# Sums of squares of 38 norms in a two-layer decoder trunk: five of eight channel blocks squared in f32 and added on VectorE, four products with ones instead of eight

## What was changed

All norms but the two n1 norms of the first pass, 38 of 40, are summed in another way. Channel blocks 0 to 4 are squared to f32, and VectorE adds them in four additions of 128x512 (`sq_add`); the fourth writes the sum of the five blocks as bf16. TensorE multiplies this sum and the squares of blocks 5, 6 and 7 with ones, four products instead of eight. ScalarE and VectorE alternate over two f32 half buffers in `SQ`, with waits in both directions. The additions are put into VectorE's list between the additions to `X`: for n2, behind `wout_add` 2 to 5 of each half.

```diff
+    def sqfirst(name):
+        flat = (U if name == "u" else VN)[:].rearrange("p a b -> p (a b)")
+        return flat[:, 0:1024].bitcast(F32)
+    SQ_F32 = SQ[:].rearrange("p a b -> p (a b)").bitcast(F32)
+    def sqpart(name, dc):
+        return sqfirst(name) if dc == 0 else SQ_F32[:, (dc % 2) * 512:(dc % 2) * 512 + 512]
+    def added(i, n):
+        return i > 0 or n != "n1"
+    NADD = 4
...
-            for dc in range(8):
-                on.wait_ge("sq", i, n, tt, dc)
-                mm = pe.matmul(bank(b), lhsT=ONESB[:], rhs=sqbuf(buf, dc), start=(dc == 0), stop=(dc == 7))
+            first = NADD if added(i, n) else 0
+            for dc in range(first, 8):
+                if dc == first and first:
+                    on.wait_ge("sqadd", i, n, tt, NADD)
+                else:
+                    on.wait_ge("sq", i, n, tt, dc)
+                mm = pe.matmul(bank(b), lhsT=ONESB[:], rhs=sqbuf(buf, dc), start=(dc == first), stop=(dc == 7))
...
-            act.activation(out=sqbuf(buf, dc), in_=src(dc, tt), func=AF.Square).then_inc(*C.tick("sq", i, n, tt, dc))
+            if added(i, n) and dc <= NADD:
+                if dc in (1, 2) and prev["norm"]:
+                    on.wait_ge("sqadd", *prev["norm"], dc + 2)
+                elif dc >= 3:
+                    on.wait_ge("sqadd", i, n, tt, dc - 2)
+                if dc == NADD:
+                    prev["norm"] = (i, n, tt)
+                out = sqpart(buf, dc)
+            else:
+                out = sqbuf(buf, dc)
+            act.activation(out=out, in_=src(dc, tt), func=AF.Square).then_inc(*C.tick("sq", i, n, tt, dc))
...
+        def sq_add(i, n, tt, k, buf):
+            on.wait_ge("sq", i, n, tt, k)
+            if k > 1:
+                on.wait_ge("sqadd", i, n, tt, k - 1)
+            out = sqbuf(buf, NADD) if k == NADD else sqfirst(buf)
+            dve.tensor_tensor(out=out, in0=sqfirst(buf), in1=sqpart(buf, k),
+                              op=ALU.add).then_inc(*C.tick("sqadd", i, n, tt, k))
...
             for dco in range(8):
                 wout_add(i, 0, dco)
+                if 2 <= dco <= NADD + 1:
+                    sq_add(i, "n2", 0, dco - 1, "v")
             wout_add(i, 1, 0)
             for dco in range(1, 6):
                 wout_add(i, 1, dco)
+                if dco >= 2:
+                    sq_add(i, "n2", 1, dco - 1, "u")
                 if dco >= 2:
                     norm_h(i, "n2", 0, 2 * dco - 4, xs)
                     norm_h(i, "n2", 0, 2 * dco - 3, xs)
...
                     ff2_add(i, q, k // 8, k % 8)
+                    if more and q == 2 and 2 <= k <= 2 * NADD and k % 2 == 0:
+                        sq_add(i + 1, "n1", 0, k // 2, "u")
...
                 ff2_add(i, 3, 0, dco)
                 if more:
                     norm_h(i + 1, "n1", 0, dco, ms)
+                if 2 <= dco <= NADD + 1:
+                    if last:
+                        sq_add(i, "nf", 0, dco - 1, "v")
+                    else:
+                        sq_add(i + 1, "n1", 0, dco - 1, "u")
...
+                    elif what == "sq1" and 1 <= k <= NADD:
+                        sq_add(i + 1, "n1", 1, k, "u")
...
                 ff2_add(i, 3, 1, dco)
...
+                if 2 <= dco <= NADD + 1:
+                    if last:
+                        sq_add(i, "nf", 1, dco - 1, "v")
+                    else:
+                        sq_add(i + 1, "n1", 1, dco - 1, "u")
```

More of the change, by code:

```diff
@@ L531, in scalar_program @@
         act, on = nc.scalar, Waits(nc.scalar, C)
+        prev = {"norm": None}
         def square(i, n, tt, dc, src, buf):
```

## What the kernel has to compute

```python
D_MODEL, BATCH, SEQ, DEPTH = 1024, 8, 4096, 2
def rms_norm(x, g):
    xf = x.astype(jnp.float32)
    y = xf * lax.rsqrt(jnp.mean(xf * xf, axis=-1, keepdims=True) + EPS)
    return (y * g.astype(jnp.float32)).astype(x.dtype)

def reference(x, ...):
    for l in range(DEPTH):
        h = rms_norm(x, norm1_g[l])                     # "n1"
        proj = jnp.einsum('bsd,dc->bsc', h, w_in[l])
        ...                                             # gating unit and convolution -> mix
        x = x + jnp.einsum('bsc,cd->bsd', mix, w_out[l])
        h = rms_norm(x, norm2_g[l])                     # "n2"
        f = jnp.square(jax.nn.relu(jnp.einsum('bsd,df->bsf', h, w_ff1[l])))
        x = x + jnp.einsum('bsf,fd->bsd', f, w_ff2[l])
    return rms_norm(x, final_g)                         # "nf"
```

## The kernel as it stood

| | |
|---|---|
| time before, median of 3 | 2781.72 us |
| time of the profiled execution | 2783.47 us |
| span of its slowest core | 2782.4 us |
| granted clock of the cores | 0.991 to 0.995 |
| TensorE matmul (PE) busy | 2692.9 us, 97%, 13157 matmuls |
| VectorE (DVE) busy | 1373.1 us, 49% |
| ScalarE (ACT) busy | 909.4 us, 33% |
| chain that ended last | PE 86%, DVE 4%, DMA 3%, ACT 3% |

### Profiler output for the unedited kernel

The page is one execution under the profiler, slowest core; times in us unless marked ns, Lnnn a source line. Parts: engine busy times, 40 slices in busy tenths (PEclk is TensorE's granted clock), DMA queues, the critical chain, the costliest instruction groups (busy, mean ns, idle before and its releaser), DMA issues.

```text
span 2782.4 us, 38413 instructions; the slowest of 8 cores (2769.5 to 2782.4 us)
## 1 busy us (share of the span) xinstructions
PE 2692.9 (97%) x13157; PEld 1279.6 (46%) x13157; DVE 1373.1 (49%) x2144; ACT 909.4 (33%) x1489; POOL 120.3 (4%) x196
## 2 busy tenths in 40 slices
PE   5799998999999999999999999999999999999998
PEld 2444445444454444544445444544445444454443
DVE  3653347543655344643456434464454643446434
ACT  2431135312452113622236222361233521245113
POOL 2010000100000000000000000000000000000000
PEclk9999999999999999999999999999999999999999
DMA  8899909997553212431265221352235422233201
GB/s 156 210 200 193 175 5 220 205 194 195 164 186 106 90 61 88 158 120 61 91 200 179 76 76 61 106 182 74 78 122 182 152 78 74 77 106 137 76 31 61
DMA packets 150011, 348.14 MB, mean 125 GB/s; under 512 B 16448, under 2 KB 92352, under 8 KB 123072
## 3 DMA queue, kind: packets, MB, share of 16 engines
q0 software_dynamic: 71008, 184.56, 27.1%
q1 hardware_dynamic: 78816, 161.12, 18.6%
HBM read 303.71 MB, written 88.08 MB: 141 GB/s over the span
## 4 chain that ended last, share of the span: by engine, by line
PE 86%; DVE 4%; DMA 3%; ACT 3%; issue 2%; SPq 1%; DVEq 0%; POOL 0%; ACTq 0%; POOLq 0%
PE ps L416 31%; PE ps L404 31%; PE ps L385 8%; PE ps L345 5%; PE ps L314 3%; PE ps L302 2%; PE ps L282 2%; PE ps L295 2%; PE ps L324 2%; DMA W<-w_in 1%; DVE W L819 1%; SPq L1151 1%; DMA spd<-MIX 1%; DVE X L785 1%; DVE SQ L912 1%
## 5 line engine op out<-in xcount | busy, mean ns | idle before, releaser
L404 PE MATMUL ps<-H,W 128*128 128x512 bf16 x4096 | 894.5, 379 | 6.7 <-DVE H L778 6.7
L416 PE MATMUL ps<-F,W 128*128 128x512 bf16 x4096 | 893.1, 379 | 2.3 <-DVE F L939 2.3
L404 PEld LDWEIGHTS ps<-H,W 128*128 128x128 bf16 x4096 | 400.6, 98 | 491.4 <-issue 10.4
L416 PEld LDWEIGHTS ps<-F,W 128*128 128x128 bf16 x4096 | 399.9, 98 | 488.0 <-issue 8.4
L949 DVE TENSOR_TENSOR X<-ps,X 128x512 f32<-128x512 f32 x512 | 353.9, 691 | 487.4 <-PE ps L416 487.1
L657 ACT ACTIVATE SIG<-ps 128x512 f32<-128x512 f32 x256 | 152.9, 597 | 850.0 <-PE ps L404 846.1
L939 DVE TENSOR_TENSOR F<-ps,SIG 128x512 bf16<-128x512 f32 x256 | 176.7, 691 | 255.4 <-ACT SIG L657 254.4
L939 DVE TENSOR_TENSOR F<-ps,RT 128x512 bf16<-128x512 f32 x256 | 176.9, 691 | 224.0 <-ACT RT L657 223.7
L657 ACT ACTIVATE RT<-ps 128x512 f32<-128x512 f32 x256 | 152.8, 597 | 283.2 <-PE ps L404 279.0
L385 PE MATMUL ps<-MIX,W 128*128 128x512 bf16 x1024 | 226.4, 379 | 2.7 <-DVE MIX L920 2.4
L778 DVE SCALAR_TENSOR_TENSOR H<-X,PV,NSD 128x512 bf16<-128x512 f32 x208 | 149.6, 743 | 52.8 <-ACT NSD L564 45.2
(11 more groups left out here) (91 smaller groups left out, 1410.3 us busy)
## 6 DMA issues: line engine op xcount, KB each, us to landing
W<-wbd POOLq DMA_DIRECT2D x132, 1024.0 KB, 6.1
wbd<-W SPq DMA_DIRECT2D x44, 1024.0 KB, 11.3
W<-w_ff POOLq DMA_DIRECT2D x32, 1024.0 KB, 47.5
W<-tapd SPq DMA_DIRECT2D x24, 1024.0 KB, 5.6
X<-xT SPq DMA_DIRECT2D x64, 256.0 KB, 9.0
outT<-X SPq DMA_DIRECT2D x16, 1024.0 KB, 4.4
MIX<-xT SPq DMA_DIRECT2D x48, 256.0 KB, 2.8
spd<-MIX SPq DMA_DIRECT2D x32, 256.0 KB, 3.5
```

Of the source, the lines that this page charges most:

```text
L404: mm = pe.matmul(bank(b), lhsT=W[:, s, dc, (hc % 4) * 128:(hc % 4 + 1) * 128], rhs=H[:, dc, tsl(tt)], start=(dc == 0), stop=(dc == 7))
L416: mm = pe.matmul(bank(b), lhsT=W[:, s, hc, (dco % 4) * 128:(dco % 4 + 1) * 128], rhs=Fb[:, tt, hc, :], start=(hc == 0), stop=(hc == 7))
```

## On the chip

The kernel needs nearly the same time, 0.48% more.

| | before | after |
|---|---|---|
| time, median of 7 runs | 2781.72 us | 2795.16 us |
| ratio, 95% interval | | 1.0048 (1.003 to 1.0065) |
| slowest core of the profiled execution | 2782.4 us, clock 0.993 | 2794.1 us, clock 0.989 |
| fastest core of it | 2769.5 us, clock 0.993 | 2778.2 us, clock 0.995 |

The change makes the kernel slower by about half a per cent, 13.4 us. Three of the seven runs of each kernel fell in a slower state (2818 to 3067 us before, 3214 to 3281 us after): the medians count them, the ratio and its interval leave them out (medians of the other four: 2779.2 and 2793.3 us). The page of the kernel after: parts 1 and 5 (records of some matmuls are missing in it, x4019 stands for 4096). L300 is the product with ones, L422 the first feed-forward product, L815 the new addition.

A forecast was written before the change was run, and what follows sets the result against it. The prediction took TensorE, busy for 97% of the span, to bound the kernel. It summed 19 us saved in n1 and nf and 18 us lost in n2 to about -1 us, hence 2780 us, range 2763 to 2796 us.

The forecast's parts named there:

- they hide, and 19 us come off: Feed-forward stages, norms n1 and nf: VectorE's additions fit beside TensorE's 1.75 us groups; 22 x 0.87 = 19 us saved.
- VectorE, not TensorE, sets the end in n2: Both n2 sums: VectorE's added work delays the last squares; TensorE leaves (n2, 1) 2.2 us later, 18 us lost over 8.
- The rival for a slower kernel: Behind n2: VectorE's backlog also delays relu products; a pass loses 4 us instead of 2.2, giving 2795 us.

## Review

### Why the prediction was wrong: near the mark on n2, too high a gain for n1 and nf

The main cause of the slower kernel is the place of the additions in the norms n2: with the change in the 16 norms n2 alone the kernel took 2802.18 us, with it in the 22 norms n1 and nf alone 2773.85 us, beside 2782.89 us before. The prediction was 2780 us (2763 to 2796), no change, and the time was 2795.16 us, 0.48% slower. The time lies inside the range, but a loss was missed. The step that failed is the one on n1 and nf, "they hide, and 19 us come off": they gave 9 us. A second term, the clock, had been put at nothing and cost 2.5 us a core.

- **That VectorE, not TensorE, sets the end in n2: right.** The prediction read it from additions to `X` that ran back to back and from rounds with writes of `H` that took 1.9 us against TensorE's 1.75. It put the last square 2.6 us later, and the loss at 1.3 us at the sum of (n2, 0) and 2.2 us a pass by both. Measured: last square 2.67 us later, 10.8 / 8 = 1.35 us at the first, 0.69 us at the second, 2.04 us a pass, 16.3 us in all against 18 forecast. Four additions that nobody uses, with all eight products kept, already made the kernel 13.2 us slower (2796.09 us), so it is VectorE's time that costs, and four products fewer bring nothing there: TensorE resumed 0.36 us behind the last square of (n2, 0) with four products and with eight alike.

- **That the additions of n1 and nf hide and "19 us come off": the step that failed.** The change there alone gained 9 us (2773.85 us beside 2782.89). By stretch (mean of the cores), the kernel after gains 7.7 us in the feed-forward part instead of 14 x 0.87 = 12.2, and 1.8 us in the input part instead of 7 x 0.87 = 6.1. Two things take the rest.
  - In passes 1, 3 and 5 the sum of the next pass's (n1, 1) stands directly behind a feed-forward group. There VectorE has products of relu (L976 below), writes of the final norm and additions of squares (L815) to do, and the sum (L300) waits 1.4 to 1.7 us for the last addition, 4.4 us in three passes, where it gains 0.87 each time. The prediction named only stages with an addition to `X`, not this one. Timeline of the kernel after, core 7, end of pass 3:

```profile
1401.88 0.69 DVE L976 TENSOR_TENSOR F<-ps,RT 128x512 bf16<-128x512 f32 x1
1402.48 0.68 DVE L815 TENSOR_TENSOR U<-U,SQ 128x512 bf16<-128x512 f32 x1
...
1403.31 1.14 PE L300 MATMUL ps<-U,ONESB 128*128 128x512 bf16 x4 [1.38 <-DVE U L815]
```

  - In passes 2, 4 and 6 TensorE gets to the convolution earlier by the four products of (nf, 1), but the convolution's input comes by DMA behind the stores and loads of `X`. Behind the start of the pass the stores start after 11.42 us in the kernel before and after 11.35 us in the kernel after (mean of 24 places: three passes, 8 cores). They wait for the scaling by the norm, and its Ln on ScalarE starts 6.96 us behind the start of the pass with either kernel: in ScalarE's list it stands behind the first sigmoid and a table load, and these, not the sum, set its start. TensorE comes to the convolution 0.86 us earlier (30.38 us instead of 31.24), and the first load of the input is issued 29.4 us behind the start of the pass in both. So TensorE waits longer, 7.2 us a core instead of 4.15 in the three passes, and matmuls saved ahead of a fixed transfer are given back.

- **The clock: not in the prediction.** In the kernel after, the granted clock fell to 0.5 behind the sum of (n2, 0) at 12 of 64 places, never before, and each fall costs 1.7 us, 2.5 us a core. At the convolution's wait in passes 2, 4 and 6 there were 12 stretches of 3.4 us at 0.5 instead of 5, on the 8 cores together. All falls are spread unevenly, and the metric is the slowest core: the two cores of clock 0.989 needed 2794 us, the one of 0.995 needed 2778.2 us. Before the change the cores differed by 12.9 us too, but at a clock of 0.993 at both ends; what parts them there stays open.

- **The rival for a slower kernel** was a backlog of VectorE that delays the relu products behind n2, 4 us a pass and 2795 us. The time was met by luck, the mechanism was not: behind the sum of (n2, 1) the feed-forward part is shorter than before or equal in every variant (0.0 us with the change in n2 alone).

The sum with measured terms, mean of the cores in the profiled executions: n2 +16.3, falls behind its sum +2.5, n1 and nf -9.5, start +1.0 us, together +10.3 us; the slowest cores differ by 11.7 us in the profiled executions and the medians by 13.4 us. The +1.0 us ahead of the first projection stands in all variants (0.8 to 1.5), where the code of the first norm is unchanged; its cause stays open.

### What to carry to other kernels

An engine that is half idle over the whole span can be full in exactly the stretch where another engine waits for it: cost a shift of work at each place, not by busy shares. A sum that ends with its last operand is not shortened by fewer terms, and time saved ahead of a transfer with a fixed start is returned at the next wait for it. Short waits of TensorE strewn between a few matmuls cost twice at some of the places here, once as the wait and once as a lower clock behind it.

### What the runs showed of the hardware that was not expected

The clock fell without a long pause. In the kernel after, core 0, pass 7, TensorE waited 1.09, 0.73 and 0.22 us around the products of the sum, and the clock then stood at 0.50, its level of 1.2 GHz, for 3.4 us (the end of the row at 0.79 and the three rows at 0.50). First the timeline of PE, then the table of windows (busy us of PE, PEld, DVE, ACT and POOL with their counts, granted clock, DMA share, GB/s).

```profile
2527.83 9.88 PE L403 MATMUL ps<-MIX,W 128*128 128x512 bf16 x45
2538.79 0.38 PE L300 MATMUL ps<-VN,ONESB 128*128 128x512 bf16 x1 [1.09 <-ACT VN L584]
2539.90 0.38 PE L300 MATMUL ps<-VN,ONESB 128*128 128x512 bf16 x1 [0.73 <-ACT VN L584]
2540.50 0.54 PE L300 MATMUL ps<-VN,ONESB 128*128 128x512 bf16 x1 [0.22 <-ACT VN L584]
```

```profile
2540.00:2541.00 1.00, 0.78 (x3) 0.28 (x3) 0.23 (x1) 0.98 (x2) 0.00 (x0) 0.79 1.06 320
2541.00:2542.00 1.00, 1.00 (x4) 0.29 (x2) 0.00 (x0) 0.83 (x2) 0.00 (x0) 0.50 0.98 311
2542.00:2543.00 1.00, 1.00 (x4) 0.32 (x3) 0.00 (x0) 0.99 (x2) 0.00 (x0) 0.50 0.92 287
2543.00:2544.00 1.00, 1.00 (x4) 0.41 (x3) 0.00 (x0) 0.79 (x2) 0.00 (x0) 0.50 1.05 320
2544.00:2545.00 1.00, 1.00 (x7) 0.40 (x5) 0.60 (x1) 0.00 (x0) 0.00 (x0) 1.00 0.97 344
```

It did not fall every time: waits of 0.95, 0.73 and 0.50 us in pass 2 of that core left the clock at 1.00, and what decides it is not shown. With the eight products kept and the same four additions beside them, it never did, in 64 places: in pass 2 of core 2 six products ran without a gap, and the two waits behind them were 0.39 and 0.22 us. Of the Trainium skill, the page "TensorE: Matmul & The Clock Gate", section "Part 1: The HAM clock gate (the "warmup" mystery)", says that the clock has two levels and is set by how busy the array has lately been; the two levels are those of this trace.

An f32 addition of 128x512 from SBUF to SBUF took 0.68 us by itself and came every 0.60 us in a row. The Trainium skill, page "VectorE: DVE Perf Modes", section "The TRN2 errata — SBUF-src ops pay a fixed extra latency per instruction", gives 691 ns for it; the trace agrees within 2% (680 and 682 ns).
